# Sample state sums placed before the projection's last units, attention's constants before its cache pages, last small stores on two queues

## The diff under test

In the projection, VectorE and TensorE do step 8 (VectorE) or 9 (TensorE) and the later ones ahead of their unit instead of behind it, and a step 12 comes after the last unit. The output `y` moves to step 9 on VectorE; the eight decay multiplies of the states stand together behind it with one wait in place of eight; the eight sums on TensorE are spread two to a step over steps 9 to 12, their adds likewise. SyncE stores the states as they come and `y` ahead of the last two. In attention, SyncE loads the first value rows behind the first bias tile and waits for the four `lam` vectors before the other three bias tiles; both page queues wait for the four `s_bias` transfers before their first page; ScalarE issues `sel` and `sign` ahead of `s_bias`. The last 16 small stores of the sample's attention output, all SyncE's before, are split eight and eight over SyncE and ScalarE.

```diff
--- before.py
+++ after.py
@@ -703,9 +703,10 @@
             sp.dma_start(f_own_col.rearrange("p b r -> p (b r)"), spread(t["own_cols"])).then_inc(f_s_in, 16)
 
         def few_stores(sp):
-            sp.wait_ge(f_y_up, 1 + G)
-            sp.dma_start(t["mix"][SEQ:SEQ + DEC, 0:D_SSM], f_y).then_inc(f_stored, 16)
             for b in range(DEC_B):
+                if b == DEC_B - 2:
+                    sp.wait_ge(f_y_up, 1 + G)
+                    sp.dma_start(t["mix"][SEQ:SEQ + DEC, 0:D_SSM], f_y).then_inc(f_stored, 16)
                 sp.wait_ge(f_added, b + 1)
                 sp.dma_start(t["ssm_s"][b], f_state[:, b, :]).then_inc(f_stored, 16)
             sp.wait_ge(f_stored, 16 * (DEC_B + 1))
@@ -762,7 +763,7 @@
                                    stop=True)
                 mm.then_inc(f_diag, 1)
             elif at >= 10:
-                for b in (2, 3) if at == 10 else range(4, DEC_B):
+                for b in range(2 * at - 18, 2 * at - 16):
                     few_new(pe, b)
 
         def few_scalar(act, at):
@@ -787,7 +788,7 @@
             elif at == 7:
                 act.wait_ge(f_turned, 1)
                 act.activation(f_bcT, q_bc, ACT.Copy).then_inc(f_bc, 1)
-            elif at == 11:
+            elif at == 10:
                 act.wait_ge(f_y_up, 1)
                 for i in range(G):
                     part = slice(i * HALF, (i + 1) * HALF)
@@ -795,9 +796,8 @@
                 act.wait_ge(f_squared, G)
                 root(act, f_rs[:], f_ss[:], HALF, eps[0:DEC]).then_inc(f_rooted, 1)
 
-        def few_add(dve, v, b):
+        def few_add(dve, b):
             sb = f_state[:, b, :]
-            v.step(dve.tensor_tensor(heads(sb), heads(sb), wide(f_et[:, b, :], per_head), ALU.mult))
             dve.wait_ge(f_new, b + 1)
             dve.tensor_tensor(sb, sb, q_new[b % 2][:], ALU.add).then_inc(f_added, 1)
 
@@ -857,7 +857,7 @@
                 v.settle()
                 dve.tensor_copy(f_u[:], f_dt[:]).then_inc(f_own_up, 1)
                 dve.tensor_copy(f_ea[:], f_dt[:]).then_inc(f_el_up, 1)
-            elif at == 10:
+            elif at == 9:
                 dve.wait_ge(f_off, 1)
                 v.step(dve.tensor_tensor(heads(f_y), heads(q_o), wide(f_eac[:], few_head), ALU.mult))
                 dve.wait_ge(f_diag, 1)
@@ -865,17 +865,22 @@
                 v.step(dve.tensor_tensor(f_y, f_y, f_skip, ALU.add))
                 dve.wait_ge(f_gated, 1)
                 dve.tensor_tensor(f_y, f_y, f_z, ALU.mult).then_inc(f_y_up, 1)
+                for b in range(DEC_B):
+                    sb = f_state[:, b, :]
+                    v.did(dve.tensor_tensor(heads(sb), heads(sb), wide(f_et[:, b, :], per_head), ALU.mult))
+                v.settle()
                 for b in range(2):
-                    few_add(dve, v, b)
-            elif at == 11:
-                for b in range(2, DEC_B):
-                    few_add(dve, v, b)
-                dve.wait_ge(f_rooted, 1)
-                v.step(dve.reciprocal(f_rs[:], f_rs[:]))
-                for i in range(G):
-                    part = slice(i * HALF, (i + 1) * HALF)
-                    dve.scalar_tensor_tensor(out=f_y[:, part], in0=f_y[:, part], scalar=f_rs[:, i:i + 1], in1=gn[0:DEC, part],
-                                             op0=ALU.mult, op1=ALU.mult).then_inc(f_y_up, 1)
+                    few_add(dve, b)
+            elif at >= 10:
+                for b in range(2 * at - 18, 2 * at - 16):
+                    few_add(dve, b)
+                if at == 11:
+                    dve.wait_ge(f_rooted, 1)
+                    v.step(dve.reciprocal(f_rs[:], f_rs[:]))
+                    for i in range(G):
+                        part = slice(i * HALF, (i + 1) * HALF)
+                        dve.scalar_tensor_tensor(out=f_y[:, part], in0=f_y[:, part], scalar=f_rs[:, i:i + 1],
+                                                 in1=gn[0:DEC, part], op0=ALU.mult, op1=ALU.mult).then_inc(f_y_up, 1)
 
         with nc.Block() as block:
             @block.sync
@@ -1034,6 +1039,8 @@
                     if n == 4:
                         dve.wait_ge(a_done, 1)
                         v.step(dve.tensor_scalar(nega[:], nega[:], -1.0, None, ALU.mult))
+                    if n >= FEW + 8:
+                        few_vector(dve, v, n - FEW)
                     take_vector(dve, v, n)
                     r = block_row(n)
                     if r is not None:
@@ -1048,8 +1055,9 @@
                         ssd_vector(dve, v, *ssd_phase(n))
                     if n == FEW:
                         out_vector(dve, v, PT - 1)
-                    if n >= FEW:
+                    if FEW <= n < FEW + 8:
                         few_vector(dve, v, n - FEW)
+                few_vector(dve, v, N - FEW)
 
             @block.tensor
             def _(pe):
@@ -1058,6 +1066,8 @@
                 for n in range(N):
                     if n == 1 or n == 3:
                         sum_tensor(pe, (n + 1) // 2)
+                    if n >= FEW + 9:
+                        few_tensor(pe, n - FEW)
                     unit(pe, n)
                     if n == 1:
                         pe.wait_ge(consts, 16 * N_CONST)
@@ -1067,8 +1077,9 @@
                         sums_tensor(pe)
                     if ssd_phase(n) is not None:
                         ssd_tensor(pe, *ssd_phase(n))
-                    if n >= FEW:
+                    if FEW <= n < FEW + 9:
                         few_tensor(pe, n - FEW)
+                few_tensor(pe, N - FEW)
         st.end_pass()
 
 
@@ -1455,9 +1466,9 @@
             eng.dma_start(t["mix"][i * P:(i + 1) * P, D_SSM:], o[i % 2][:].rearrange("p h e -> p (h e)")).then_inc(
                 o_stored[i % 2], 16)
 
-        def sample_store(eng, r):
+        def sample_store(eng, r, hs=range(HD)):
             eng.wait_ge(s_done, r + 1)
-            for h in range(HD):
+            for h in hs:
                 for g in range(4):
                     at = SEQ + (4 * r + g) * DEC_S
                     row = g * NR + h * DEC_S
@@ -1471,15 +1482,18 @@
                 for h in range(HD):
                     sp.dma_start(bias[:, h, :], bass.AP(t["fan"].tensor, h * P * FAN + SEQ - 1 - (PT - 1) * P,
                                                         [[FAN - 1, P], [1, SEQ]])).then_inc(bias_in[h], 16)
-                value_rows(sp, 0)
+                    if h == 0:
+                        value_rows(sp, 0)
+                        sp.wait_ge(lq_in, 16 * 4)
                 value_rows(sp, 1)
                 sp.wait_ge(pages_in, 16)
+                sp.wait_ge(s_bias_in, 16 * DEC_S)
                 for n in range(0, SETS * SET_PAGES, 2):
                     fetch(sp, n)
                     if n % 4 == 2 and 2 + n // 4 < PT:
                         value_rows(sp, 2 + n // 4)
                 store(sp, PT - 1)
-                sample_store(sp, SETS - 1)
+                sample_store(sp, SETS - 1, range(0, HD // 2))
                 sp.wait_ge(s_stored, 16 * 16 * SETS)
                 for k in range(2):
                     sp.wait_ge(o_stored[k], 16 * (PT // 2))
@@ -1487,6 +1501,7 @@
             @block.gpsimd
             def _(pool):
                 pool.wait_ge(pages_in, 16)
+                pool.wait_ge(s_bias_in, 16 * DEC_S)
                 for n in range(1, SETS * SET_PAGES, 2):
                     fetch(pool, n)
 
@@ -1497,12 +1512,12 @@
                 act.dma_start(ident[:], t["ident"]).then_inc(consts, 16)
                 act.dma_start(gd[:], spread(t["g_diff_norm"])).then_inc(consts, 16)
                 act.dma_start(vS[:], t["v_all"][SEQ:SEQ + DEC, :]).then_inc(sel_in, 16)
+                act.dma_start(sel[:], t["sel_w"]).then_inc(sel_in, 16)
+                act.dma_start(sign[:], t["sign_w"]).then_inc(sel_in, 16)
                 for tok in range(DEC_S):
                     act.dma_start(s_bias[tok::DEC_S, :],
                                   bass.AP(t["line"].tensor, X_OFF - PAST - tok, [[0, 8], [LINE, HD], [1, PAST + DEC_S]])
                                   ).then_inc(s_bias_in, 16)
-                act.dma_start(sel[:], t["sel_w"]).then_inc(sel_in, 16)
-                act.dma_start(sign[:], t["sign_w"]).then_inc(sel_in, 16)
                 lambdas(act, None, None, lq, prod, sums, lam, lam_ready, lam_back)
                 act.wait_ge(zeroed, 2)
                 grow(act, 0)
@@ -1518,6 +1533,7 @@
                     for step in steps(U):
                         sample_scalar(act, *step)
                 square(act, UNITS - 1)
+                sample_store(act, SETS - 1, range(HD // 2, HD))
 
             @block.vector
             def _(dve):
```

## What the kernel has to compute

```python
def decoder_layer(h, p_l, conv_buf, ssm0, past_k, past_v, pos0, lam_init, ...):
    proj = rmsnorm(h, g_mix) @ w_in
    z, xbc, dt_raw, q, k, v = jnp.split(proj, SPLIT_AT, axis=-1)
    ...
    y, ssm_final = ssd_chunked(xs * dt[..., None], adt, bh, ch, ssm0, ...)
    y = y + d_skip[:, None] * xs
    y = y.reshape(bsz, seqlen, D_SSM) * jax.nn.silu(z)
    ...
    o = diff_attention(q, k_all, v_all, pos0, lam, rel_bias)
    o = rmsnorm(o, g_diff_norm) * (1.0 - lam_init)
    h = h + jnp.concatenate([y_ssm, y_diff], axis=-1) @ w_out
    h = h + peer(...)
    h = h + (p_l @ w_ple) * jax.nn.sigmoid(rmsnorm(h, g_ple) @ w_ple_gate)

def ssd_chunked(xdt, adt, b, c, state0, chunk):
    ...
    states = jnp.einsum('bclhn,bhcl,bclhp->bchpn', bc, decay_states, xc)
    new_states = jnp.einsum('bhzc,bchpn->bzhpn', chunk_decay, states)
    y_off = jnp.einsum('bclhn,bchpn,bhcl->bclhp', cc, states_in, jnp.exp(a_cs))
    return (y_diag + y_off), final

def diff_attention(q, k, v, q_pos0, lam, rel_bias):
    s = jnp.einsum('bqhmd,bkhmd->bhmqk', q_blk, k) * scale
    s = jnp.where(rel >= 0, s + bias[None, :, None], NEG_INF)
    pm = jax.nn.softmax(s, axis=-1)
    w = pm[:, :, 0] - lam * pm[:, :, 1]
    return jnp.einsum('bhqk,bkhe->bqhe', w, v)
```

## Where the time went without the edit

| | before |
|---|---|
| device time, median of 3 (range) | 3619.85 us (3616.92 to 3624.68) |
| profiled execution, its own time | 3622.24 us |
| span of that profile | 3620.6 us |
| mean granted TensorE clock | 0.724 of full speed |
| PE, DVE, ACT, POOL busy | 62%, 61%, 33%, 35% of the span |
| projection, from the span's start to the barrier's release | 0 to about 519.8 us |
| attention, to the release of the next barrier | about 519.8 to 783.6 us |
| experts, to the end | about 783.6 to 3620.6 us |

### One profiled run, no edit

The page is one execution under the profiler, slowest core; times in us unless marked ns, Lnnn a source line. Parts: engine busy times, 40 slices in busy tenths (PEclk is TensorE's granted clock), DMA queues, the critical chain, the costliest instruction groups (busy, mean ns, idle before and its releaser), DMA issues.

```text
span 3620.6 us, 33678 instructions
## 1 busy us (share of the span) xinstructions
PE 2243.5 (62%) x9892; PEld 770.6 (21%) x9892; DVE 2217.7 (61%) x5337; ACT 1178.6 (33%) x3713; POOL 1274.6 (35%) x1243
## 2 busy tenths in 40 slices
PE   8999967869563654456355545644563654467775
PEld 3556533435110111011011101100110111012222
DVE  5335334525988558746855875586578557855555
ACT  2122214423433322422242232224222322344444
POOL 0000012301444444444434444444444443434442
PEclk9899978989675766567566757656675766577787
DMA  2211138955999999999999999999999999999997
GB/s 101 72 51 62 55 117 291 367 216 201 415 417 421 420 421 420 414 418 420 415 409 421 419 413 418 421 412 406 422 421 414 410 421 415 411 398 415 417 415 329
DMA packets 216450, 1260.05 MB, mean 348 GB/s; under 512 B 28677, under 2 KB 31450, under 8 KB 80882
## 3 DMA queue, kind: packets, MB, share of 16 engines
q0 software_dynamic: 165008, 1147.82, 77.2%
q1 hardware_dynamic: 46170, 101.78, 7.8%
q10 hardware_dynamic: 5088, 8.30, 0.7%
HBM read 1238.27 MB, written 24.05 MB: 349 GB/s over the span
## 4 chain that ended last, share of the span: by engine, by line
DMA 40%; PE 15%; DVE 8%; issue 7%; ACT 5%; POOL 3%; ACTq 0%; POOLq 0%; DVEq 0%; SPq 0%
DMA ex_ring<-in_expert_uv,ex_idx_cur 38%; PE ex_acc L2688 6%; PE ex_pk L2254 3%; DVE ex_ring L2628 3%; POOL ex_ring L2510 3%; PE ex_pk L1767 2%; ACT ex_diag L2566 2%; ACT ex_coef L2560 2%; DMA ex_ring<-in_expert_uv,ex_idx_few 1%; PE ex_pk L2122 1%; ACT ex_act_out L2557 1%; PE ex_pt L1737 1%; DVE ex_work L1911 1%; DVE ex_work L1904 1%; PE ex_acc L2671 0%
## 5 line engine op out<-in xcount | busy, mean ns | idle before, releaser
L2628 DVE CUSTOM_DVE_ANT_0 ex_ring<-ex_ring,ex_rows 128x1024 f32<-128x1024 f32 x1056 | 1291.4, 1224 | 846.6 <-DMA ex_ring<-in_expert_uv,ex_idx_cur 811.3
L2510 POOL DMA_INDIRECT ex_ring<-in_expert_uv,ex_idx_cur x1024 | 1140.3, 1114 | 1585.6 <-PE ex_acc L2688 1345.4
L2688 PE MATMUL ex_acc<-ex_ring,ex_diag 128*32 128x512 f32 x4096 | 826.5, 894 | 1106.0 <-ACT ex_diag L2566 1105.9
L2557 ACT ACTIVATE ex_act_out<-ex_dots 128x2 f32<-128x2 f32 x528 | 107.3, 203 | 1699.8 <-DVE ex_dots L2628 1688.6
L2688 PEld LDWEIGHTS ex_acc<-ex_ring,ex_diag 128*32 128x32 f32 x4096 | 97.8, 129 | 1770.0 <-ACT ex_diag L2566 1720.4
L2566 ACT ACTIVATE ex_diag<-ex_pick_row,ex_coef 128x32 f32<-128x32 f32 x1056 | 281.9, 314 | 50.5 <-ACT ex_coef L2560 1.5
L2560 ACT ACTIVATE ex_coef<-ex_act_out,ex_gate_cur 128x1 f32<-128x1 f32 x1024 | 245.6, 286 | 16.8
L1767 PE MATMUL ex_pk<-ex_w,ex_aT 128*128 128x512 f32 x512 | 249.8, 630 | 0.0
L340 PE MATMUL pj_bank<-pj_aT,pj_wbuf 128*128 128x512 f32 x512 | 226.8, 598 | 5.1 <-DVE pj_aT L529 5.1
L2254 PE MATMUL ex_pk<-ex_w,ex_aT 128*128 128x512 f32 x256 | 135.0, 674 | 25.9 <-issue 25.9
L1737 PE MATMUL ex_pt<-ex_wo,ex_aT 128*128 128x512 f32 x256 | 130.6, 654 | 9.2 <-DMA ex_wo<-in_w_out 9.2
(11 more groups left out here) (422 smaller groups left out, 2517.6 us busy)
## 6 DMA issues: line engine op xcount, KB each, us to landing
at_ring<-in_cache_kT POOLq DMA_DIRECT2D x64, 256.0 KB, 7.0
at_ring<-in_cache_kT SPq DMA_DIRECT2D x64, 256.0 KB, 8.4
at_ring<-in_cache_v SPq DMA_DIRECT2D x64, 256.0 KB, 8.9
at_ring<-in_cache_v POOLq DMA_DIRECT2D x64, 256.0 KB, 6.1
ex_ring<-in_expert_uv,ex_idx_cur POOLq DMA_INDIRECT x1024, 13.4
pj_wbuf<-in_w_in SPq DMA_DIRECT2D x6, 2048.0 KB, 9.9
ex_ring<-in_w_queryT SPq DMA_DIRECT2D x4, 2048.0 KB, 16.4
pj_aT<-in_xT_all SPq DMA_DIRECT2D x4, 1024.0 KB, 12.1
```

Of the source, the lines that this page charges most:

```text
L2510: pool.indirect_dma_start(ring[:, c % RING, :], None, t["expert_uv"], bass.IndirectOffsetOnAxis((idx_cur[k % 2] if k < LAST else idx_few)[ ...
L2557: act.activation(act_out[:, half, :], dots[:, half, :], ACT.Gelu).then_inc(gelu_done, 1)
L2628: dve.tensor_tensor_reduce(out=u, in0=u, in1=rows[:, j, :], scale=1.0, scalar=0.0, op0=ALU.mult, op1=ALU.add, accum_out=dots[:, q % HALVES ...
L2688: mm = pe.matmul(acc[n][quarter(j), :], diag[:, q % HALVES, p, :], ring[:, c % RING, D + n * 512:D + (n + 1) * 512], start=False, stop=las ...
```

## Measured

The kernel needs nearly the same time, 0.48% less.

| | before | after |
|---|---|---|
| median of 7 | 3623.83 us (3616.92 to 3626.44) | 3605.08 us (3602.36 to 3610.88) |
| profiled execution, its own time | 3622.24 us | 3608.59 us |
| release of the first barrier | 519.77 us | 507.93 us |
| attention, release to release | 263.84 us | 258.45 us |
| experts, to the end of the span | 2837.0 us | 2840.5 us |

The change made the kernel faster: ratio 0.9952, 95% interval 0.9942 to 0.9962, 18.75 us between the medians. The two profiled executions lie 13.65 us apart by their own times (3622.24 - 3608.59): the first two stages together were 17.2 us shorter in the one of after, and the experts' stage, which is the same program in both, was 3.5 us longer.

A forecast was written before the change was run, and what follows sets the result against it. The prediction took three places at or before barriers to bound the kernel, with savings ahead of the experts' stage kept. Gains of 12.5 + 8 + 3 = 23.5 us gave 3596 us, range 3585 to 3606.

The forecast's parts named there:

- Attention's end: End of attention: half of SyncE's 16 small stores (5.69 us) go to ScalarE, leaving 2.8 us; 3 us gained.
- Projection: Projection's tail: with state sums ahead of the last unit, the first barrier releases at 506 to 508; 12 to 13 us gained.
- Attention's start: Start of attention: VectorE's waits for lam (9.8 us) and sign (10.3 us) shrink to little; 8 us gained, between 2 and 15.
- The hole behind the first score: Attention, 560 to 580 us: DMA engines busy only 0.74, so 5 us empty; an earlier first score fills them.
- The feared other side: Page-bound attention pays the constants' 8 to 12 us fully; TensorE stalls on VectorE's eight multiplies, eating projection's gain; about 3628 us.

## Looking back

### Why the prediction was right in its direction and wrong in one term

**The main cause.** The kernel is faster because most of the sample's state sums and their stores no longer stand behind the projection's last unit, in a stretch in which no large matmul ran and the barrier waited for them. The first barrier releases at 507.93 us instead of 519.77: 4.1 us because the last unit's result comes sooner, 7.8 us because less stands behind it. With the changed projection alone the kernel took 3607.83 us against 3623.07, ratio 0.9957 (0.9941 to 0.9974); with the changed attention alone it took 3618.47 us against 3622.81, ratio 0.9987 (0.9977 to 0.9997). Of the projection's part, reordering only the stores gave 3.2 us of 11.7 by the trace; the rest needs the sums moved. Attention's end adds 2.6 us.

**Projection, forecast 12 to 13 us, release at 506 to 508: right in kind and nearly in size, but the size by luck.** It measured 11.8 us and 507.93. The division inside was off, and two errors cancelled. I expected the last unit to end 1 to 2 us sooner; its result is taken 4.1 us sooner (496.35 instead of 500.43). Its matmuls begin 2.6 us sooner, as a wait of 4.23 us of TensorE for VectorE ahead of it is gone, and they take 1.96 us instead of 3.64. That second part is TensorE's clock, which I had left out: in the kernel before, the granted clock was 1.00 up to 493, 0.76 from 493 to 496 and 0.50 from 496.0 to 500.5, behind those 4.23 us of idle time, and in the kernel after it stayed at 1.00. In all four traces with the old sums the wait is 4.23 us and the last unit takes 3.64 us; in all four with the new ones it takes 1.95 or 1.96. And I expected 3.8 us from the last issued store to the release, as before; it is 8.0 us behind GpSimd's last issue (499.43 + 0.54 to 507.93). In three other kernels with the changed projection it was 8.05 to 8.18 us. With the old sums GpSimd's last issue ended at 504.1, and SyncE's stores up to 516.0 hid what follows it; in the four traces with the old sums the release came 3.3 to 3.8 us behind SyncE's last issue. By that measure SyncE's last issue at 499.06 would allow a release near 503 in the kernel after, 5 us sooner than measured. So the tail is now probably set by GpSimd's last stores and what follows them; no run changed those alone, and this stays an inference.

**Attention's start, forecast 8 us, 2 to 15: wrong. This is the step that failed.** I read two waits of VectorE, 9.8 us for the `lam` vectors and 10.3 us for `sign`, both small constants of attention, and reasoned that if they come earlier, the sample's first score comes earlier. The waits did shrink, to 4.1 us and nothing, and TensorE had done its work ahead of the first score 30.3 us behind the release instead of 37.5. So the 8 us were there on the engines' side. But the first score also needs 16 pages of the cache, and it began 40.8 us behind the release instead of 40.6. The pages went out 16 us later after the release than before (18.7 us against 2.7), not 8, since they were held until the four `s_bias` transfers had landed. VectorE then waited 8.2 us for a bias tile, and TensorE 10.5 us for pages. In all eight traces of the kernels before and after and their variants, with the first page issued 19 us, 8 us or 3 us behind the release, the first score begins 39.8 to 41.1 us behind the release, and each time a transfer of pages ended the last wait. The old waits were slack: what bound the first score was the landing of its pages. The Trainium skill (DMA: Bandwidth & Descriptors, section "Issuing engines are not separate DMA queues") says that transfers from all issuing engines run on the same 16 DMA engines and interleave; the trace agrees: `sign` took 27.1 us from its issue to its landing among the pages and 3.1 us ahead of them, and GpSimd's first 16 pages took 17.0 us (median) beside the constants and 6.0 us behind them, so that the score came no earlier and no later.

**The hole behind the first score.** In the kernel before, the DMA engines were busy only 0.74 of the 20 us from 560 on, just behind the first score, and an earlier first score was to fill these 5 us. The hole was filled: the DMA share of the 10 us around the first score rose from 0.56 to 0.92. But while pages were held, the share in the first two stretches of 10 us behind the release was 0.62 and 0.83 instead of 0.75 and 1.05. What was won behind the score had been left idle ahead of it: over the 50 us the shares add up to 4.45 before and 4.38 after.

**Attention's end, half of SyncE's last 16 small stores moved to ScalarE, forecast 3 us: right in kind and nearly in size, 2.6 us.** From the copy of the sample's output to the release it took 15.75 us instead of 18.36.

**The sum.** 12.5 + 8 + 3 = 23.5 us was forecast, and 11.8 + 0 + 2.6 = 14.4 us is what the stages show, beside 18.75 us between medians (interval of the ratio 0.9942 to 0.9962, that is 14 to 21 us). The 4.3 us between the two are not assigned to a stage. The term of attention's start accounts for most of what was forecast too much. The measured 3605.08 us lies at the upper edge of 3585 to 3606. The forecast stood on a median of 3619.85 us for the kernel before, where the seven executions give 3623.83. The 5.4 us by which attention differs between the two profiled executions must not be read as a gain of the loads: 2.6 us are the end, and 2.8 us are smaller than what attention varies from one execution of the same code to the next (260.8 and 263.8 us).

**The feared other side.** A loss was feared if TensorE stalled on VectorE's eight multiplies and if the constants ahead of the first page were paid in full. TensorE did stall, for 0.74 us, not enough to eat anything. The first page was delayed by 16 us, more than the 8 to 12 us feared, and the first score came 0.2 us later: the delay replaced waits that were there already.

### What to carry to other kernels

Look first at the stretch between the last large matmul and a barrier: work there that only waited for its place in the program can move ahead, and its gain arrives almost whole (11.7 us here). Look at the granted clock of the last units too: a wait of 4.23 us ahead of one was followed by matmuls at half the clock. A wait for a small constant is a gain only if the thing it feeds has nothing else to wait for; ask what the next consumer needs from the same transfer engines, and when those bytes can be there. Before a difference of a few us in a transfer-bound stage is given a cause, trace the same program a second time.

### What the runs showed of the hardware

- The same program differed by stage between executions at nearly the same mean clock (0.724 and 0.727): attention 263.8 and 260.8 us for the kernel before, 255.4 to 265.0 us over the four traces with its attention code. The experts' stage, the same in all eight, took 2837.0 to 2840.5 us.
- One place where attention varied is the last block of key pages. With the store order alone changed, TensorE waited 7.52 us for them while GpSimd and SyncE had already issued pages of values; from VectorE's taking of the third score of the second set to that of the fourth it took 18.1 us there, and 9.6 us in the full change.

```profile
698.63 6.34 PE L1270 MATMUL at_p_a<-at_ring,at_qc 128*32 128x512 f32 x32 [7.52 <-DMA at_ring<-in_cache_kT]
```

- An issue can take far longer than its usual 0.34 us. In the kernel before, two pages took SyncE 11.31 us to issue (5.30 and 5.24 us), with the ring of buffers not yet used up and the DMA share at 1.04 to 1.05. Full DMA engines alone don't explain it: from 549.77 to 559.77 the share was 1.05 too, and two pages took 1.44 us there. The cause stays open.

```profile
535.09 11.31 SPq L1207 DMA_DIRECT2D at_ring<-in_cache_kT  x2
...
554.22 1.44 SPq L1207 DMA_DIRECT2D at_ring<-in_cache_kT  x2
```

- TensorE's granted clock was 0.50, its lower level of 1.2 GHz, through the first 40 us of attention in the kernels before and after alike, after a stretch without large matmuls. The first score's matmuls fell into it or just behind it: its 32 took 5.49 us in after, and the 32 of a later block at the full clock took 3.64 us.
